# Twelve of sixteen later modulation pieces multiplied and summed on VectorE in a fused hybrid decoder layer

## The diff under test

Pieces 0 to 11 of the sixteen are now multiplied by a column of `c_act` and added up in SBUF by VectorE, one instruction each over 128 x 2048; TensorE then sums each total over the partitions with one product with ones (`ada_total`). Pieces 12 to 15 stay on TensorE. Pieces 0 to 8 alternate between two slots, later ones use one. The places of the two rounds' bias additions, of the columns' transfers, of the clearing of `y_rows` and of the loads in SyncE's list move with it. The diff, cut to its core:

```diff
@@ -182,6 +182,17 @@
         one = ones_r[:].bitcast(F32)
         gate1b = arena[:, 5 * SLOT_W + 2 * KC * P:5 * SLOT_W + 2 * KC * P + D]
+        ada_slots = [ada_slot, arena[:, base + 1024:base + 3072]]
+        ada_sum = [arena[:, base + 4096:base + 6144], arena[:, base + 8192:base + 10240]]
+        TWO_SLOTS, ON_DVE = 9, 12
+        def ada_place(n):
+            return n % 2 if n < TWO_SLOTS else 0
+        def ada_load(n):
+            return 16 * sum(ada_place(i) == ada_place(n) for i in range(n + 1))
         def ada_first(j):
             at = base + 4096 * j if j < 3 else 5 * SLOT_W
...
@@ -406,19 +424,42 @@
                 sp.dma_start(pos_i[:, 0:NT], positions[0].rearrange("(t p) -> p t", p=P)).then_inc(pos_in, 16)
             load_half(0, 1)
             sp.wait_ge(hT_ps, KC)
-            sp.dma_start(ada_slot, ada_rows[:, 0, 2048:4096]).then_inc(ada2_in, 16)
-            load_half(1, 0)
-            load_half(1, 1)
-            for n in range(1, 2 * KC):
-                sp.wait_ge(ada_used, KC + n)
+            def load_ada(n):
+                if n == 1:
+                    sp.wait_ge(ada_used, KC)
+                if n >= 2:
+                    sp.wait_ge(ada_acc, min(n - 1 if n < TWO_SLOTS else n, ON_DVE))
+                if n > ON_DVE:
+                    sp.wait_ge(ada_used, KC + 2 + n - ON_DVE)
                 lo = 2048 * (1 + n // KC)
-                sp.dma_start(ada_slot, ada_rows[:, n % KC, lo:lo + 2048]).then_inc(ada2_in, 16)
-                if n in (1, 2):
-                    load_half(2, n - 1)
-                elif n % NT in (0, 1):
-                    ch = n // NT + 2
+                sp.dma_start(ada_slots[ada_place(n)], ada_rows[:, n % KC, lo:lo + 2048]
+                             ).then_inc(ada2_in[ada_place(n)], 16)
+            def load_cols(ch):
+                if ch >= 3:
                     sp.wait_ge(proj_done, NT * (ch - 2))
-                    load_half(ch, n % NT)
+                for half in range(2):
+                    load_half(ch, half)
+            load_ada(0)
+            load_cols(1)
+            load_ada(1)
+            load_cols(2)
+            for n in range(2, 6):
+                load_ada(n)
+            load_cols(3)
+            for n in range(6, 9):
+                load_ada(n)
+            load_cols(4)
+            load_ada(9)
+            load_cols(5)
+            load_ada(10)
+            sp.wait_ge(mod_out, 16)
+            sp.wait_ge(gates_kept, 1)
+            load_bias(sp, 2)
+            for n in range(11, 2 * KC):
+                load_ada(n)
             for j in range(4):
                 if j < 2:
...
@@ -553,10 +594,8 @@
             for u in range(QK_FIRST, QK_LAST + 1):
                 m, t, ch = u - QK_FIRST, u % NT, u // NT
-                if m == 1:
+                if m == 4:
                     columns(0)
-                if m == KC + 2:
-                    columns(1)
                 tt = t + (NT if ch != C_QK0 else 0)
                 v = xg[:, m % 2, :].rearrange("p (h d) -> p h d", h=8)
                 xr = v[:, :, 0:ROPE_DIM]
@@ -576,7 +615,8 @@
                 link(pool.tensor_tensor(xr, xr, csb, ALU.mult))
                 pool.tensor_tensor(xr, xr, swp, ALU.add).then_inc(rope_ok, 1)
-            pool.wait_ge(ada_used, 3 * KC)
+            columns(1)
+            pool.wait_ge(ada_used, KC + 2 + 2 * KC - ON_DVE)
             link(pool.memset(zeros, 0.0))
             pool.dma_start(y_rows.rearrange("(p r) n -> p r n", p=P),
                            zeros.unsqueeze(1).to_broadcast([P, 4 * SEQ // P, CH])).then_inc(zero_out, 16)
...
@@ -672,11 +712,22 @@
         def _(pe):
             pe.wait_ge(consts, 6)
-            def ada(lhs_k, rhs, first, last):
+            def ada_total(r):
+                pe.wait_ge(mod_rows, 4 + r)
+                pe.wait_ge(ada_acc, KC if r == 0 else ON_DVE)
                 for j in range(4):
-                    mm = pe.matmul(ps[32 * j:32 * j + 32, 7, :], crep[:, lhs_k, :], rhs[:, j * CH:(j + 1) * CH],
-                                   start=first, stop=last, tile_position=(0, 32 * j))
+                    mm = pe.matmul(ps[32 * j:32 * j + 32, 7, :], one[:, 0:32], ada_sum[r][:, j * CH:(j + 1) * CH],
+                                   start=True, stop=(r == 0), tile_position=(0, 32 * j))
+                mm.then_inc(ada_used, 1)
+            def ada_piece(n):
+                pe.wait_ge(ada2_in[ada_place(n)], ada_load(n))
+                for j in range(4):
+                    mm = pe.matmul(ps[32 * j:32 * j + 32, 7, :], crep[:, n % KC, :],
+                                   ada_slots[ada_place(n)][:, j * CH:(j + 1) * CH],
+                                   start=False, stop=(n == 2 * KC - 1), tile_position=(0, 32 * j))
                 mm.then_inc(ada_used, 1)
             def first_rows(j):
@@ -730,14 +781,6 @@
                 for i, (lhsT, rhs) in enumerate(passes):
                     mm = pe.matmul(out_ps, lhsT, rhs, start=(k == 0 and i == 0), stop=(k == KC - 1 and i == 2))
                 return mm
-            def ada_more(u):
-                if u == 0:
-                    pe.wait_ge(mod_rows, 4)
-                if u == KC:
-                    pe.wait_ge(mod_rows, 5)
-                pe.wait_ge(ada2_in, 16 * (u + 1))
-                ada(u % KC, ada_slot, u % KC == 0, u % KC == KC - 1)
             pe.wait_ge(whi_ok, 1)
             pe.wait_ge(wlo_ok, 1)
@@ -753,7 +796,6 @@
                         mm.then_inc(proj_done, 1)
                 if k in (1, 3):
                     first_rows(k // 2 + 2)
-            ada_more(0)
             for u in range(2, NU):
                 ch, t = divmod(u, NT)
...
@@ -773,8 +815,12 @@
                         b = [w(ch)[:, k, :] for w in (w_hi, w_lo)]
                     mm = split_product(ps[:, u % 3, :], a, b, k)
                 mm.then_inc(proj_done, 1)
-                if u <= 2 * KC:
-                    ada_more(u - 1)
+                if u == KC + 2:
+                    ada_total(0)
+                if u == 2 * KC + 1:
+                    ada_total(1)
+                if 2 * KC + 2 <= u < 4 * KC + 2 - ON_DVE:
+                    ada_piece(u - 2 * KC - 2 + ON_DVE)
                 if QK_FIRST <= u - 1 <= QK_LAST:
                     transposes_of(u - 1)
...
@@ -1360,6 +1400,10 @@
                     act.activation(KT[:, 0:2, t * P:(t + 1) * P], src[:, 2:4, :], ACT.Copy).then_inc(qk_stored, 1)
                 else:
                     dst = QT if ch == C_QRES else KT
+                    if t == 0 and ch == C_QRES:
+                        act.wait_ge(ada_acc, TWO_SLOTS - 1)
+                    if t == 0 and ch == C_KRES:
+                        act.wait_ge(ada_used, KC + 1)
                     act.activation(dst[:, 2:6, t * P:(t + 1) * P], src, ACT.Copy).then_inc(qk_stored, 1)
             for u in range(NU):
@@ -1372,6 +1416,8 @@
                 elif ch == C_VNAT:
                     act.activation(VN[:, t, :], bank, ACT.Copy).then_inc(proj_act, 1)
                 elif ch == C_VRES:
+                    if t == 0:
+                        act.wait_ge(ada_used, KC + 2)
                     act.activation(VR[:, t, :], bank, ACT.Copy).then_inc(proj_act, 1)
                 else:
                     m = u - QK_FIRST
@@ -1379,10 +1425,6 @@
                         act.wait_ge(rope_ok, m - 1)
                     act.activation(sq[:, m % 2, :], bank, ACT.Square).then_inc(proj_act, 1)
                     seed(st[:, 32:40], st[:, 40:48], var_ok, 1 + m + 1, seed_ok)
-                if u == KC + 2:
-                    act.wait_ge(mod_out, 16)
-                    act.wait_ge(gates_kept, 1)
-                    load_bias(2)
                 if t in (1, 2):
                     split_hi(ch + 1, t - 1)
...
@@ -1589,7 +1631,7 @@
             def mod_round(r):
-                dve.wait_ge(ada_used, KC * (r + 1))
+                dve.wait_ge(ada_used, (KC, KC + 1, KC + 2 + 2 * KC - ON_DVE)[r])
                 dve.wait_ge(bias_in, 64 * (r + 1))
                 dve.tensor_tensor(modr[:], modr[:], ps[:, 7, :], ALU.add).then_inc(mod_rows, 1)
                 dve.wait_ge(mod_rows, r + 4)
@@ -1675,7 +1717,21 @@
             link(dve.tensor_tensor(C, C, K, ALU.add))
             pi_in = float(np.nextafter(np.float32(np.pi), np.float32(0)))
             link(dve.tensor_scalar(C, C, pi_in, -pi_in, ALU.min, ALU.max))
-            dve.tensor_scalar(A, A, pi_in, -pi_in, ALU.min, ALU.max).then_inc(trig_arg, 1)
+            dve.tensor_scalar(A, A, pi_in, -pi_in, ALU.min, ALU.max).then_inc(r_arg, 1)
+            ADA_AFTER = {2: (0, 1, 2, 3), 5: (4,), 6: (5, 6), 8: (7,), 11: (8,), 12: (9,), 15: (10,), 16: (11,)}
+            def ada_piece(n):
+                r, k = divmod(n, KC)
+                dve.wait_ge(ada2_in[ada_place(n)], ada_load(n))
+                w, total, c_k = ada_slots[ada_place(n)], ada_sum[r], crep[:, k, 0:1]
+                if k == 0:
+                    ins = dve.tensor_scalar(total, w, c_k, None, ALU.mult)
```

(43 more changed lines are left out.)

## The program it belongs to

```python
c_act = silu(c)                                       # (1, 1024)
mod = c_act @ w_ada + b_ada                           # (1, 6 * 1024)
shift1, scale1, gate1, shift2, scale2, gate2 = split(mod, 6)

h = rms_norm(x, g_norm_mix) * (1 + scale1) + shift1   # x (512, 1024)
proj = h @ w_in                                       # (512, 3072)
o_dil = dilated_attention(rope(rms_norm(q)), rope(rms_norm(k)), v)
o_sb = stick_breaking_attention(qb, kb, vb)
g_dil, g_sb = split(sigmoid(h @ w_branch_gate), 2)
merged = g_dil * (o_dil @ w_branch_dil) + g_sb * (o_sb @ w_branch_sb)
x = x + gate1 * (merged @ w_out)

h2 = rms_norm(x, g_norm_ffn) * (1 + scale2) + shift2
x = x + gate2 * hierarchical_moe(h2)                  # 32 experts, top 2 in the top group
```

## Baseline

| what | before |
|---|---|
| time, median of 3 runs | 943.56 us (942.84 to 945.4) |
| profiled execution, its time | 940.12 us |
| its span | 938.2 us |
| TensorE matmul busy | 877.9 us (94%) |
| VectorE busy | 468.2 us (50%) |
| ScalarE busy | 217.5 us (23%) |
| GpSimd busy | 136.6 us (15%) |
| DMA | 275.05 MB, mean 293 GB/s |
| TensorE idle before the modulation pieces, for their loads | 1.4 us |
| store of columns to `mod_2`, issue to landing | 2.7 us |

### One profiled run, no edit

The page is one execution under the profiler, slowest core; times in us unless marked ns, Lnnn a source line. Parts: engine busy times, 40 slices in busy tenths (PEclk is TensorE's granted clock), DMA queues, the critical chain, the costliest instruction groups (busy, mean ns, idle before and its releaser), DMA issues.

```text
span 938.2 us, 11727 instructions
## 1 busy us (share of the span) xinstructions
PE 877.9 (94%) x4406; PEld 513.2 (55%) x4406; DVE 468.2 (50%) x842; ACT 217.5 (23%) x345; POOL 136.6 (15%) x168
## 2 busy tenths in 40 slices
PE   2899999999989899999999999999999999898887
PEld 2666788988867576588553444344344433333333
DVE  2541555448797877733754344344434424343325
ACT  3442332335334443403110000000000000000330
POOL 1100211304233011613000000000000000000000
PEclk9999999999999999999999999999999999999999
DMA  9977765510332204452889999999999999999996
GB/s 310 352 261 247 258 224 180 195 75 13 113 108 90 90 0 176 164 232 93 355 348 413 420 421 422 421 421 421 422 421 422 422 422 421 423 421 422 422 416 271
DMA packets 67630, 275.05 MB, mean 293 GB/s; under 512 B 8756, under 2 KB 29756, under 8 KB 40452
## 3 DMA queue, kind: packets, MB, share of 16 engines
q1 hardware_dynamic: 61940, 264.41, 71.5%
q0 software_dynamic: 3952, 9.19, 2.6%
q10 hardware_dynamic: 1696, 0.87, 0.4%
HBM read 263.71 MB, written 14.70 MB: 297 GB/s over the span
## 4 chain that ended last, share of the span: by engine, by line
PE 39%; SPq 20%; DMA 3%; DVE 2%; ACT 1%; issue 1%; DVEq 0%
SPq L447 16%; PE ps L1130 12%; PE ps L731 7%; PE ps L1149 7%; PE ps L1104 4%; DMA arena<-in_w_expert_down 3%; SPq L455 3%; PE ps L938 1%; PE ps L930 1%; PE ps L1114 1%; ACT slot_r L1534 1%; PE ps L1139 1%; PE ps L894 1%; PE ps L914 1%; PE ps L1217 1%
## 5 line engine op out<-in xcount | busy, mean ns | idle before, releaser
L1130 PE MATMUL ps<-arena,hT 128*64 128x512 f32 x1024 | 229.1, 597 | 5.6 <-DMA arena<-in_w_expert_up 4.9
L1130 PEld LDWEIGHTS ps<-arena,hT 128*64 128x64 f32 x1024 | 69.8, 137 | 147.2 <-issue 132.8
L2064 DVE TENSOR_SCALAR hT<-hT 128x256 f32<-128x256 f32 x32 | 9.4, 294 | 238.6 <-ACT hT L1519 238.6
L1149 PE MATMUL ps<-arena,hT 128*64 128x512 f32 x512 | 116.9, 599 | 12.2 <-DMA arena<-in_w_expert_down 12.1
L731 PE MATMUL ps<-slot_r,xs_r 128*128 128x512 f32 x320 | 106.2, 404 | 0.8 <-issue 0.6
L731 PE MATMUL ps<-xs_r,slot_r 128*128 128x512 f32 x320 | 101.5, 398 | 4.4 <-ACT arena L1393 1.8
L731 PE MATMUL ps<-slot_r,hT_r 128*128 128x512 f32 x224 | 88.1, 394 | 0.0
L731 PEld LDWEIGHTS ps<-slot_r,xs_r 128*128 128x128 f32 x320 | 77.4, 262 | 11.1 <-issue 2.9
L1149 PEld LDWEIGHTS ps<-arena,hT 128*64 128x64 f32 x512 | 34.1, 137 | 73.9 <-issue 58.6
L731 PEld LDWEIGHTS ps<-xs_r,slot_r 128*128 128x128 f32 x320 | 58.1, 188 | 19.9 <-issue 3.3
L1515 ACT ACTIVATE hT<-ps,slot_rstd 128x512 f32<-128x512 f32 x32 | 22.0, 687 | 200.8 <-PE ps L1104 200.8
(11 more groups left out here) (304 smaller groups left out, 1087.3 us busy)
## 6 DMA issues: line engine op xcount, KB each, us to landing
arena<-in_w_expert_gate SPq DMA_DIRECT2D x64, 1024.0 KB, 24.7
arena<-in_w_expert_up SPq DMA_DIRECT2D x64, 1024.0 KB, 26.8
arena<-in_w_expert_down SPq DMA_DIRECT2D x32, 2048.0 KB, 29.4
xn<-in_w_ada SPq DMA_DIRECT2D x16, 1024.0 KB, 4.9
arena<-in_w_in SPq DMA_DIRECT2D x12, 1024.0 KB, 8.1
arena<-in_w_ada SPq DMA_DIRECT2D x8, 1024.0 KB, 12.2
arena<-in_w_branch_gate SPq DMA_DIRECT2D x4, 2048.0 KB, 8.5
xs<-in_x SPq DMA_DIRECT2D x8, 512.0 KB, 8.1
```

The source lines that it names most:

```text
L1130: mm = pe.matmul(ps[64 * h:64 * h + 64, 2, :], xeT[:, xb, k, CAP * j:CAP * (j + 1)], w_gu(b)[:, :, k, 256 * h:256 * h + 256], start=(k == ...
L1149: mm = pe.matmul(ps[64 * h:64 * h + 64, 4, :], hhT[:, f % 2, 64 * (f // 2):64 * (f // 2) + 64], w_dn(b)[:, f, h * CH:(h + 1) * CH], start= ...
```

## A guess before measuring

The prediction took TensorE to set the pace through the projection, with later stages following. Its sum was 943.6 - 11 + 4 + 6 = 942.6, given as 942.5 us, range 937 to 948.

## On the chip

New time over old: 1.0075, so slower.

The changed kernel took 951.30 us (median of 5 runs, 948.96 to 952.95) against 942.84 us for the kernel before (5 runs, 941.53 to 945.4): a ratio of 1.0075, 95% interval 1.0053 to 1.0097. It is slower by about 7 us by this ratio. The profiled execution took 948.96 us, with a span of 947.2 us.

A forecast was written before the change was run, and what follows sets the result against it.

The forecast's parts named there:

- Ten pieces less on TensorE win 10 us, and a microsecond of load waits: Projection, TensorE: ten pieces of about 1.0 us each go, 10 us, and about 1 us of waiting for loads.
- Single-slot loads and VectorE's full schedule give back 4 us: Projection: pieces 9 and 11 wait over 1 us each, the last modulation round adds 1.1 us; 4 us of stalls in all.
- The clearing lands near 215 in the old time and costs 6 us: Softmax's second maximum: it waits for GpSimd's clearing, late behind the second modulation round and columns; cost 6 us.
- A microsecond won in the projection arrives at the end: Stages after the projection: they follow it, so a microsecond won there was expected to arrive at the end.
- The slower case given, 949 us: Projection and clearing: two late single-slot loads hold TensorE 4 us more and the clearing takes its full 14.3 us.

## Review

### Why the prediction was wrong

The forecast was 942.5 us (937 to 948), no change beyond 2% the likeliest; the kernel took 951.3 us. It is slower by 0.75%, which is clear of noise and outside the range, though under 2%. The main cause of the outcome is the late clearing of the expert rows, which the forecast had seen and priced too low. With only that clearing put back ahead of the second columns' transfer, the changed kernel took 939.0 us where the kernel before took 944.4 us (ratio 0.9957 instead of 1.0075): the lateness costs 11 us, give or take 3, and without it the change gains 4. The forecast had 6 us and 7 us for these two.

Point by point:

- *Ten pieces less on TensorE win 10 us, and a microsecond of load waits.* Mis-sized. A query/key unit fell from 7.35 to 6.20 us, so a piece behind such a unit was worth its 1.06 us and more. But the pieces behind units 1 to 3 were free: TensorE waits there for the copies and low parts of the first weights whether they run or not. Three equal products put back behind units 1 to 3 left the time at 935.7 us (0.9914); behind units 5 to 7 they made it 939.9 us (0.9966).
- *Single-slot loads and VectorE's full schedule give back 4 us.* Too high for the cause named. Pieces 9 and 11, which were to wait over 1 us each for their loads in the single slot, waited 0.18 and 0.22 us. All such waits of VectorE come to 4.7 us in four places, the two long ones earlier, and TensorE lost only 1.3 us, ahead of the second sum, waiting for piece 11. Together with the first point the two errors cancel up to the end of the projection: the forecast had it end 7 us earlier, and the first softmax maximum started 6.0 us earlier (194.92 for 200.96). That they cancel is luck.
- *The clearing lands near 215 in the old time and costs 6 us.* The place and the mechanism were right: it landed at 209.6, 14.6 us after the first maximum began, and VectorE waited 7.5 us for it. The failed step is the size: the forecast charged idle time and nothing else. While TensorE stood still for 6.65 us its granted clock fell to 1.2 GHz, from 212.0 to 218.8 us, and the step that followed took 9.4 us instead of 7.75. With 28 useless products to keep TensorE busy through the same wait, the kernel took 945.8 us (1.0020 instead of 1.0075), with the clock at its upper level through that stretch. The Trainium skill, page TensorE: Matmul & The Clock Gate, section "Part 1: The HAM clock gate", says that the clock drops to 1.2 GHz when the array has been idle; by that rule, the trace agrees.
- *A microsecond won in the projection arrives at the end.* Right in the test made: 3.2 us of products behind units 5 to 7 cost 3.7 us, give or take 3. But with the clearing put back in its place the first maximum started 6.8 us earlier than before and only about 4 us arrived. The trace shows where some 2 us of this went: TensorE stands still for 2.03 us ahead of the last products, behind a branch of 6.11 us that took 0.35 us in the kernel before. The forecast had no term for that.

Of the 11 us, the traces place 7.0 us in the longer step to the second maximum (14.74 us for 7.74) and 1.65 us in the next one. Another 2.2 us appear before the output product, where the changed kernel has lower-clock stretches at 266.6 to 273.4 and 317.8 to 321.2 us, behind gaps of 2.66 and 1.85 us in TensorE's work. They are not tied to the wait: the kernel with the clearing in its place and three products put back behind units 1 to 3 has stretches of the same 6.8 and 3.4 us (from 256.1 and 307.3) behind equal gaps, and takes the same 164.2 us from the fourth maximum to that point, while the kernel before has the gaps and the upper clock, and takes 162.1. So 8.65 us are placed in the wait and the step behind it. What is left of the 11 us isn't located, and lies within the uncertainty of 3.

The range failed at its upper end for the same reason. The slower case given, 949 us, took more stalls from loads and a full 14.3 us for the clearing; it had no term for the clock.

### What to carry to other kernels

When a piece of work is moved later, follow what stands behind it in the same engine's list: here GpSimd's 4 MB clearing sat behind two tiny transfers that had become late, and putting it first was worth 11 us, give or take 3. Price a stall of TensorE as its idle time plus the lower clock afterwards, and take work off TensorE only where it has no gap: three pieces that filled gaps were worth nothing, three that did not were worth 3.7 us. The version with the clearing ahead, the second sum one unit later and the 160 filling waits took 935.75 us where the kernel before took 943.59 us (0.9927, 0.9902 to 0.9952); it is the best of these beside the one that also had three unused products in the gaps (0.9914), which can't be told from it.

### What the runs showed of the hardware

The position of code in TensorE's stream of instructions can be seen. In the changed kernel TensorE stood still for 10.8 us in the expert loop, with two block fetches in that time. No semaphore explains it, but a branch of TensorE's sequencer explains half: the loop over the experts runs twice, and the branch back to its head took 6.09 us in the changed kernel and 0.24 us in the kernel before (first row of each pair; a row gives the count, then the shortest, median and longest in ns). It ended at 717.35, and TensorE went on at 723.09, after the second fetch; what held it so long isn't shown. The second pair is the branch that passes over the extra rounds, ahead of the last products:

```profile
L1232 PEldq COMPARE_BRANCH  x2: 83/3084/6085, 711.3 to 890.8; - x2
L388 PEldq COMPARE_BRANCH  x1: 5570/5570/5570, 927.5 to 927.5; - x1
```

```profile
L1186 PEldq COMPARE_BRANCH  x2: 76/158/241, 706.5 to 883.7; - x2
L377 PEldq COMPARE_BRANCH  x1: 353/353/353, 919.6 to 919.6; - x1
```

The page of the changed kernel also counts more fetches:

```profile
q8 instruction: 39, 0.64, 0.3%
```

The kernel before had 30 (0.49 MB) and no such gap. The same holds in all twelve kernels: the four with a gap in the loop have a branch back of 5.9 to 6.1 us and 39 fetches, the eight others 0.24 us and 30. With 96 satisfied waits ahead of everything else a gap of 5.27 us appeared in the kernel before, and TensorE went on 0.3 us after its branch of 5.97 us had ended; with 80 or 160 the 11 us gap of the kernel with the clearing ahead vanished. None of this moved the time beyond its interval (before with the waits 1.0004, 0.9985 to 1.0023; the changed kernel with 160 of them 1.0073 against 1.0075). The likely reason, not tested, is that the loads of weights set the pace in that stretch: the DMA moved 417 to 420 GB/s through the gap.

A second gap, 1.5 to 2.1 us ahead of the last products, stands in every kernel made from the changed one and in none made from the kernel before. There the branch over the extra rounds took 5.6 to 6.2 us, against 0.35 to 0.46 us in the kernel before and those made from it, and TensorE's products resume within 0.1 us of its end. No filling moved it, and why that branch stays slow is open.

On VectorE the first piece of each round, a multiplication of 128 x 2048 by a column, took 1.28 us, and each further one, which also adds, 2.35 us; the profile's row for six of the latter:

```profile
L1731 DVE SCALAR_TENSOR_TENSOR arena<-xn,crep,arena x6: 2344/2351/2352, 70.2 to 148.3; 128x2048 f32<-128x2048 f32 x6
```

The Trainium skill, page Vector Engine (DVE) Microarchitecture Reference, section "Points that are easy to get wrong", says that this form "with two non-bf16 SBUF sources halves throughput". The trace agrees, with 1.8 times. The scaling itself adds little: the plain difference of two tensors of that size, VectorE's part of a weight split, took 2.29 us.
